# The weight ring's twelve slots 8256 bytes apart in place of 8192

**Trace summary.** The page is one execution under the profiler, slowest core; times in us unless marked ns, Lnnn a source line. Parts: engine busy times, 40 slices in busy tenths (PEclk is TensorE's granted clock), DMA queues, the critical chain, the costliest instruction groups (busy, mean ns, idle before and its releaser), DMA issues.

```text
span 1768.2 us, 29619 instructions
## 1 busy us (share of the span) xinstructions
PE 1698.5 (96%) x10936; PEld 1080.4 (61%) x10937; DVE 1005.5 (57%) x1673; ACT 517.6 (29%) x799; POOL 830.7 (47%) x486
## 2 busy tenths in 40 slices
PE   8999998999899999999999999999999999999997
PEld 8999996789899988898333333332323233333332
DVE  6776664567777766866575245343434356345344
ACT  6444444655644455474110010000000010010011
POOL 0000011000000038575577777777777768777773
PEclk9999999999999999999999999999999999999999
DMA  9767633226377635349899999999999999999995
GB/s 373 282 250 286 249 120 130 109 98 236 125 276 264 220 123 209 120 143 369 336 429 428 428 429 428 428 428 429 428 429 428 429 428 429 428 428 428 429 428 218
DMA packets 55695, 560.44 MB, mean 317 GB/s; under 512 B 6256, under 2 KB 7408, under 8 KB 14448
## 3 DMA queue, kind: packets, MB, share of 16 engines
q1 hardware_dynamic: 55344, 559.50, 78.0%
q10 hardware_dynamic: 288, 0.07, 0.0%
HBM read 558.50 MB, written 1.05 MB: 316 GB/s over the span
## 4 chain that ended last, share of the span: by engine, by line
PE 46%; DMA 33%; DVE 5%; POOL 5%; issue 5%; ACT 4%; POOLq 1%; SPq 0%; DVEq 0%; ACTq 0%
DMA stage_norms<-w_exp_in 14%; PE bank L814 11%; PE bank L816 10%; PE bank L815 10%; DMA stage_conv<-w_exp_in 8%; DMA stage_norms<-w_exp_out 7%; PE bank L1462 5%; POOL ring L2049 5%; DMA stage_conv<-w_exp_out 3%; PE bank L1556 3%; DVE bank L2109 2%; PE bank L1440 1%; DMA ring<-stream 1%; ACT w_hi L1618 1%; PE bank L941 1%
## 5 line engine op out<-in xcount | busy, mean ns | idle before, releaser
L1462 PE MATMUL bank<-ring,arena 128*64 128x512 f32 x2112 | 477.0, 597 | 29.9 <-POOL ring L2049 29.9
L1462 PEld LDWEIGHTS bank<-ring,arena 128*64 128x64 f32 x2112 | 140.9, 136 | 323.7 <-issue 217.4
L2029 POOL TENSOR_TENSOR w_lo<-ring,w_hi 128x512 fp32r<-128x512 f32 x104 | 135.3, 1342 | 379.4 <-ACT w_hi L1618 379.4
L1618 ACT ACTIVATE w_hi<-ring 128x2048 fp32r<-128x2048 f32 (+1 forms) x122 | 222.6, 1825 | 85.7 <-PE bank L814 81.3
L2128 DVE TENSOR_TENSOR w_lo<-ring,w_hi 128x2048 fp32r<-128x2048 f32 x90 | 205.7, 2286 | 67.9 <-ACT w_hi L1618 67.7
L1556 PE MATMUL bank<-ring,arena 128*64 128x512 f32 x1056 | 232.1, 592 | 0.0
L2109 DVE SCALAR_TENSOR_TENSOR res<-bank,small,res 128x256 f32<-128x256 f32 x280 | 116.0, 473 | 195.3 <-PE bank L1479 191.5
L814 PE MATMUL bank<-xs_hi,w_hi 128*128 128x256 f32 x736 | 208.8, 284 | 7.6 <-DVE xs_lo L2109 2.4
L2049 POOL COPY ring<-stage_own 128x2048 f32<-128x2048 f32 x92 | 171.8, 1897 | 82.3 <-PE bank L1462 52.0
L815 PE MATMUL bank<-xs_lo,w_hi 128*128 128x256 f32 x736 | 206.1, 280 | 0.0
L816 PE MATMUL bank<-xs_hi,w_lo 128*128 128x256 f32 x736 | 206.0, 280 | 0.0
(11 more groups left out here) (411 smaller groups left out, 2729.7 us busy)
## 6 DMA issues: line engine op xcount, KB each, us to landing
ring<-stream SPq DMA_DIRECT2D x119, 1024.0 KB, 5.6
stage_own<-w_exp_in SPq DMA_DIRECT2D x31, 2048.0 KB, 15.4
stage_conv<-w_exp_in SPq DMA_DIRECT2D x31, 2048.0 KB, 15.4
stage_gates<-w_exp_in SPq DMA_DIRECT2D x30, 2048.0 KB, 15.4
stage_norms<-w_exp_in SPq DMA_DIRECT2D x30, 2048.0 KB, 15.4
stage_gates<-w_exp_out SPq DMA_DIRECT2D x16, 2048.0 KB, 15.4
stage_norms<-w_exp_out SPq DMA_DIRECT2D x15, 2048.0 KB, 15.4
stage_own<-w_exp_out SPq DMA_DIRECT2D x15, 2048.0 KB, 15.4
```

Source lines behind the costliest of these rows:

```text
L1462: last = mm(bank[2 + gu][pr, :], xT[:, k % 4, k // 4, :], ring[:, k, c0:c0 + 512], start=False, stop=(k == KD - 1), tile_position=pos)
L1618: last = A(w_hi[:, BUF[p], part * n:part * n + n], ring[:, p % RING, part * n:part * n + n], ACT.Copy)
L2029: nc.gpsimd.tensor_tensor(w_lo[:, BUF[p], c:c + REST_COLS], ring[:, p % RING, c:c + REST_COLS], w_hi[:, BUF[p], c:c + REST_COLS].bitcast(f32),
```

**Timings so far.**

- time, median of 3 (lowest to highest): 1765.5 us (1763.8 to 1769.11)
- time of the profiled execution: 1769.92 us
- its span: 1768.2 us
- granted TensorE clock, mean: 0.995
- PE busy: 1698.5 us (96%)
- DVE, ACT, POOL busy: 1005.5, 517.6, 830.7 us
- DMA: 560.44 MB, mean 317 GB/s

**Computes.**

```python
f = swiglu(rmsnorm(h, ffn1_pre_g[l]), ffn1_w_gate[l], ffn1_w_up[l], ffn1_w_down[l])
h = h + 0.5 * rmsnorm(f, ffn1_post_g[l])
m = hybrid_mixer(rmsnorm(h, mix_pre_g[l]), w_in[l], ...)
h = h + rmsnorm(m, mix_post_g[l])
f = swiglu(rmsnorm(h, ffn2_pre_g[l]), ...)
h = h + 0.5 * rmsnorm(f, ffn2_post_g[l])
...
z = h @ w_in[l]
conv_out = conv_module(u_val, u_gate, ...)
attn = forgetting_attention(q, k, v, f_logit + b_forget[l])
mixed = jax.nn.sigmoid(gate_c) * conv_out + jax.nn.sigmoid(gate_a) * attn_out
x = x + g1 * (mixed @ w_out[l])
...
hc = xi @ w1[e] + b1[e]
g, u = hc[:, :D_EXPERT], hc[:, D_EXPERT:]
g = jnp.minimum(g, SWIGLU_LIMIT)
u = jnp.clip(u, -SWIGLU_LIMIT, SWIGLU_LIMIT)
hm = (u + 1.0) * (g * jax.nn.sigmoid(SWIGLU_ALPHA * g))
return hm @ w2[e] + b2[e]
```

**Patch.** Each ring slot gets 16 unused float32 behind its 2048, so slots start 8256 bytes apart. The ring grows by 768 bytes in each partition, and everything placed behind it moves by 768 bytes, a multiple of 256. `w_hi` and `w_lo` are laid over ring slots 6 to 11 at the same new distance. The arena loses 256 bytes and the `small` tensor 608 bytes, so that all still fits; neither was full. What is placed behind the arena moves by 512 bytes, and what is placed behind `small` by 96 bytes back. The instructions, their sizes and their order stay.

```diff
         res, _ = at_place("res", [P, KD, TOK])
-        ring, ring_at = at_place("ring", [P, SLOTS, PIECE])
+        APART = PIECE + 16
+        ring, ring_at = at_place("ring", [P, SLOTS, APART])
+        ring = ring[:, :, 0:PIECE]
...
-        ARENA = 17152
+        ARENA = 17088
...
-        w_hi, _ = at_place("w_hi", [P, SPLIT_BUFS, PIECE], f32r, over=ring_at + RING * slot_bytes)
-        w_lo, _ = at_place("w_lo", [P, SPLIT_BUFS, PIECE], f32r, over=ring_at + (RING + SPLIT_BUFS) * slot_bytes)
+        w_hi = at_place("w_hi", [P, SPLIT_BUFS, APART], f32r, over=ring_at + RING * APART * 4)[0][:, :, 0:PIECE]
+        w_lo = at_place("w_lo", [P, SPLIT_BUFS, APART], f32r, over=ring_at + (RING + SPLIT_BUFS) * APART * 4)[0][:, :, 0:PIECE]
...
-        small = sb("small", [P, 512])
+        small = sb("small", [P, 360])
```

**Effect.** The kernel needs nearly the same time, 0.33% more.

The changed kernel takes 1772.05 us (median of 20 executions, 1769.31 to 1773.81) against 1765.7 us before (20 executions, 1761.96 to 1770.77). The ratio is 1.0033, with a 95% interval of 1.0025 to 1.0042. The change costs about 6 us. Its time lies outside the forecast range of 1760 to 1770 us.

A forecast was written before the change was run, and what follows sets the result against it. It took TensorE to bound the dense stages and DMA the expert stage; with no instruction or byte removed, terms summed to 0 us, at best 3.3 us less, giving 1765 us, range 1760 to 1770 us.

The forecast's parts named there:

- TensorE bounds the dense stages, the transfers the expert stage.: Dense stages: TensorE busy 166.87 of 174 us, DMA share 0.42; expert stage: DMA share 1.01 at 428 GB/s.
- The copies and splits are no faster or slower.: ScalarE, VectorE and GpSimd copies: no collision spread seen; shorter ones would save at most 3.3 us of TensorE waits.
- Addresses do not change what an access takes, by the spread of durations; so the sum is 0 us.: All accesses: existing offsets show matmuls at 284 to 289 ns, x_hi loads at 186 to 189 ns; effect 0 us.
- Unless it hit every time alike.: Slot accesses: exception to seeing no collision spread; if so and copies got shorter, at best 3.3 us less, inside 0.3%.
- The rival: some slots now start at the offset of the moving operand, which costs TensorE 10 us, 1775 us.: w_hi and w_lo slots: a third of about 2,000 matmuls at the 5 ns spread's upper end; slower chance 0.10.

**Why the prediction was wrong.**

The prediction said 1765 us, with a range of 1760 to 1770 us, and within 0.3% with a chance of 0.80; measured was 1772.05 us, ratio 1.0033. The main cause is shown: in the dense stages behind the first feed-forward TensorE alternates weight loads from the split slots (the six slots of `w_hi` and `w_lo`) with matmuls that stream 256 tokens of `xs` or `hs`, the moving operand. With the slots starting 64 bytes behind the moving operand within 256 bytes (128 against 64), the pair can fall into a faster rhythm, 709 matmuls in the 80 us from 480 to 560 us, and mostly does; in one of its two traces it stayed at 681. The change puts the six split slots at 0, 64, 128, 192, 0 and 64 against the same 64, and its two traces have 685 and 686. Over the second feed-forward that is 202.77 us in place of 197.54 us. The change costs the kernel its fast level: the slower one of the kernel before took 202.69 us there, and none of 25 executions of the changed kernel took less than 1769.31 us, while most of the kernel before stay under 1768 us. With the split slots back at 128, and ring slots 0 to 5 still 8256 bytes apart, the kernel took 1766.43 us. With the moving operand alone put at 128, and the ring as before, it took 1775.01 us. With the ring 64 bytes further it took 1774.2 us, and with both 64 bytes further 1764.64 us.

Point by point:

- **TensorE bounds the dense stages, the transfers the expert stage.** Right in the main. Each kernel was traced twice. In the second traces the expert stage's transfers into one staging place span 918.2 us before and after (917.4 and 919.7 us in the first), so the stage doesn't hide what the dense stages lose. It does not arrive to the tenth: 8.3 us at the first of these transfers were 6.6 us at the end.
- **The copies and splits are no faster or slower.** Right to within 1%. VectorE's low part took 2280 to 2294 ns before and 2281 to 2294 after. In the mean ScalarE's rounding copy of 2048 took 1910 ns and then 1912, GpSimd's low part of 512 took 1342 and then 1350, and its copies into the ring 1897 to 1899 both times. The move of what lies behind the ring, made alone, took 1765.08 us.
- **Addresses do not change what an access takes, by the spread of durations; so the sum is 0 us.** This step failed; the term that it put at nothing was 6 to 7 us. It leaned on matmuls of 272 tokens, whose rows start at four places within 256 bytes and which took 284 to 289 ns, and on weight loads of 186 to 189 ns from x_hi. Those products lost nothing: the trace of the change has 282 to 295 ns for them and no later end (145.4 to 211.0 us, against 145.4 to 211.1). The loss came from the products of 256 tokens, which the prediction did not look at. There one starts every 113.3 ns at the fast level (59.5 us for 525 steps in the down projection), every 117.9 ns at the slower one (61.9 us) and every 117.1 ns in the changed kernel (61.5 us). A loss of 4 ns on each was not to be seen in any row that the prediction read.
- **"Unless it hit every time alike."** The prediction named the hole and passed over it. The trace that it read was an execution in which the kernel before ran its second feed-forward at the slower level throughout, 281 ns in all 176 products of `hs_hi` with `w_hi`. In its second trace it was 276 ns, also in all 176. No spread within a stage could show either.
- **The rival: some slots now start at the offset of the moving operand, which costs TensorE 10 us, 1775 us.** That the slots' place against the moving operand costs TensorE time was right, and had a chance of 0.10. But the condition was too narrow: with the high slots at 0 and the low ones at 192 within 256 bytes, none at the operand's 64, the kernel took 1770.39 us, ratio 1.0039, and with all six at 192 it took 1774.2 us. The 10 us were too much for the change (6 to 7 us). They rest on another count and another spread, 2,000 matmuls at 5 ns, so it is luck that they lie near what the two kernels that move one of the operands alone lost, 9.0 and 11.0 us.

The page "TensorE: Matmul & The Clock Gate" of the Trainium skill says, under "Step-by-step: what each phase is for", that TensorE has two independent read ports into SBUF, and that loading the next weights doesn't take bandwidth from the running matmul. Here weight loads and running matmuls were not free of each other's addresses: with nothing moved but where the moving operand starts, by 64 bytes, the same 80 us held 669 matmuls in place of 681 or 709. Whether the ports have a part in that, no run here shows.

What stays open is why a matmul in step with its weight load takes longer at some relations. Writes to the split slots are not needed for it: in the kernel with the moving operand alone moved, matmuls started 120.0 ns apart whether or not an engine was writing one. No run here shows which part of the chip the two operands meet in, nor what picks the level in an execution of the kernel before. The two levels themselves are shown, by its two traces and by the two groups of times of the kernel with both operands 64 bytes further. The rest of the 6 to 7 us beyond the 5.2 us is not settled. The 256-token products of the mixers differ in the same way: those of `y_sb_hi` with `w_hi`, at 393 to 415 us, took 276 ns in the middle in the second trace of the kernel before, and 281 ns in its first and in both of the changed kernel. But there the traces also differ by where the granted clock dips.

The first feed-forward may hold the same loss in every kernel tried. Its down projection of 272 tokens has 525 steps in 65.7 us before and 65.6 us after, 125.1 and 125.0 ns each. That is 0.46 ns for each token, as at the slower level of the 256-token products (117.9 ns for 256) and not 0.44 as at the fast one (113.3 ns). Its rows start at four places within 256 bytes; no run put them at one.

**What to carry to other kernels.**

Where TensorE is always busy, ask for its rate, the matmuls in a window without idle time, and not only for the duration of one: 80 us busy of 80 held anything from 669 to 709. Padding that separates buffers also moves each of them against every other operand. Keep the stationary and the moving operand at the relation that is known to be good (here, with what is padded still at its old place within 256 bytes), or try the few places in steps of 64 bytes. And look at two or three traces of a kernel before a forecast under 1% rests on one: a stage can have two levels, and the trace at hand may be of the one that most executions don't have.

**What the runs showed of the hardware.**

- TensorE's rate at full granted clock depended on where the two operands start relative to each other within 256 bytes. For products of 128x128 weights with 256 float32 columns one started every 113.3 ns at best (59.5 us for 525 steps of the down projection, slots at 128 against 64), every 117.1 ns (61.5 us) with the slots of the change, every 118.7 ns (62.3 us) with slots at 192 against 64, and every 120.0 ns (63.0 us) with both at 128.
- The same program ran the same 176 products at 276 ns each in one execution and at 281 ns each in another, with no product of another duration among them. The weight loads of `w_hi` beside them took 187 to 188 ns in the first and 192 ns in the second, those of `w_lo` 187 to 188 ns in both.
- The distance between slots as such did nothing measurable: slots 0 to 5 at 8256 bytes, and 8448 bytes from the high to the low group, gave a ratio of 1.0007 (0.9994 to 1.0019).
- The rate did not depend on what other engines did at the time. With both operands at 128, matmuls started 120.0 ns apart whether a split slot was being written or not, and 5 us held 44 of them at a DMA share of 0.48 and at 0.03.
